# Host-turned input, keys before queries in the first mixer, and earlier loads of the second layer's keys and gains

**Profile.** One profiled execution on the slowest core, in us unless ns is written; L12 is line 12 of the kernel. 1 busy time (PEld: TensorE's weight loads), 2 busy tenths in 40 slices (PEclk: granted clock), 3 DMA queues, 4 the chain that ended last, 5 costly groups with the idle time before them and its releaser, 6 DMA issues.

```text
span 709.9 us, 6160 instructions; the slowest of 8 cores (698.8 to 709.9 us)
## 1 busy us (share of the span) xinstructions
PE 498.4 (70%) x1885; PEld 260.2 (37%) x1885; DVE 378.6 (53%) x965; ACT 256.9 (36%) x709; POOL 172.4 (24%) x171
## 2 busy tenths in 40 slices
PE   4999999899959759676386396496666987533332
PEld 3787777875323223232132132132222634200000
DVE  4576555952383563653743843833434327838443
ACT  5476653143242333242333333423222341524222
POOL 1000000312415324234243143153320003243510
PEclk9999999987868868879889899799999876555555
DMA  9975746988999999999999999999999999999993
GB/s 261 335 246 169 237 177 214 314 278 262 300 343 327 337 330 338 341 340 335 337 335 325 345 320 343 340 326 341 337 329 342 327 319 337 342 334 343 335 341 120
DMA packets 28064, 218.32 MB, mean 308 GB/s; under 512 B 3200, under 2 KB 3584, under 8 KB 4480
## 3 DMA queue, kind: packets, MB, share of 16 engines
q0 software_dynamic: 23040, 167.78, 70.1%
q1 hardware_dynamic: 4896, 50.08, 21.4%
q10 hardware_dynamic: 96, 0.07, 0.0%
HBM read 217.79 MB, written 0.13 MB: 307 GB/s over the span
## 4 chain that ended last, share of the span: by engine, by line
DMA 38%; PE 37%; DVE 11%; issue 8%; ACT 5%; POOL 1%; SPq 0%; POOLq 0%; ACTq 0%; DVEq 0%
DMA slots<-uv,route 35%; PE ps_lg L1449 14%; PE ps_mm L1391 4%; PE ps_mm L1244 3%; DMA ring<-w 3%; PE ps_mm L1251 2%; PE ps_mm L1259 2%; ACT L737 1%; PE ps_mm L1402 1%; PE ps_lg L1444 1%; DVE product L1092 1%; ACT diag L741 1%; POOL slots L577 1%; PE ps_lg L1336 1%; DVE route L1065 1%
## 5 line engine op out<-in xcount | busy, mean ns | idle before, releaser
L1449 PE MATMUL ps_lg<-slots,diag 128*128 128x512 f32 x512 | 273.3, 680 | 117.7 <-ACT diag L741 117.7
L1092 DVE SCALAR_TENSOR_TENSOR product<-slots,h_rows 128x1024 bf16<-128x1024 f32 x160 | 194.1, 1225 | 238.5 <-DMA slots<-uv,route 236.1
L577 POOL DMA_INDIRECT slots<-uv,route x160 | 168.0, 1050 | 455.8 <-PE ps_lg L1449 262.9
L1449 PEld LDWEIGHTS ps_lg<-slots,diag 128*128 128x128 f32 x512 | 102.8, 213 | 286.7 <-ACT diag L741 187.8
L737 ACT ACTIVATE gates<-dots 128x1 f32<-128x1 f32 x160 | 31.9, 200 | 253.4 <-DVE product L1092 253.3
L1444 PE MATMUL ps_lg<-slots,diag 128*32 128x256 f32 x256 | 32.2, 616 | 61.1 <-ACT diag L741 56.8
L741 ACT ACTIVATE diag<-cf,gates 128x128 f32<-128x128 f32 (+1 forms) x160 | 61.7, 385 | 5.2
L891 DVE TENSOR_TENSOR w_lo<-ring,w_hi 128x1024 fp32r<-128x1024 f32 x32 | 37.6, 1221 | 21.7 <-ACT w_hi L607 21.7
L738 ACT ACTIVATE gates<-gates,route 128x1 f32<-128x1 f32 x160 | 47.1, 294 | 5.2
L1444 PEld LDWEIGHTS ps_lg<-slots,diag 128*32 128x32 f32 x256 | 7.1, 140 | 87.0 <-ACT diag L741 80.0
L607 ACT ACTIVATE w_hi<-ring 128x1024 fp32r<-128x1024 f32 x32 | 32.0, 1052 | 14.3 <-DMA ring<-w 14.3
(11 more groups left out here) (204 smaller groups left out, 474.8 us busy)
## 6 DMA issues: line engine op xcount, KB each, us to landing
ring<-w SPq DMA_DIRECT2D x15, 2048.0 KB, 13.6
ring_behind<-w SPq DMA_DIRECT2D x4, 2048.0 KB, 28.5
slots<-uv,route POOLq DMA_INDIRECT x160
ring<-w SPq DMA_DIRECT2D x2, 1024.0 KB, 11.5
slots<-w SPq DMA_DIRECT2D x1, 2048.0 KB, 10.7
keys<-keys_t SPq DMA_DIRECT2D x2, 1024.0 KB, 20.3
gain<-gains SPq DMA_DIRECT2D x2, 512.0 KB, 30.2
route<-masks SPq DMA_DIRECT2D x1, 640.0 KB, 20.9
```

The source lines that it names most:

```text
L577: pool.indirect_dma_start(out=slots[:, s * 2 * D:(s + 1) * 2 * D], out_offset=None, in_=uv[l], in_offset=bass.IndirectOffsetOnAxis(ap=idx[ ...
L1092: dve.scalar_tensor_tensor(out=product[:, k % 2, :], in0=slot(i)[0], scalar=1.0, in1=h_rows[:], op0=ALU.mult, op1=ALU.mult, accum_out=dots ...
L1449: ins = pe.matmul(ps_lg[:, half, :], diag[:, i % DIAGS, :], slot(i)[1][:, half * COLS:(half + 1) * COLS], start=(k == 0), stop=(k == PICKS ...
```

**Old kernel.**

| | before |
|---|---|
| time, median of 3 runs | 705.5 us (705.3 to 707.09) |
| the profiled execution: its own time | 711.89 us |
| its span (slowest core; the cores 698.8 to 709.9) | 709.9 us |
| PE busy | 498.4 us (70%) |
| DVE busy | 378.6 us (53%) |
| ACT busy | 256.9 us (36%) |
| chain that ended last, by engine | DMA 38%, PE 37%, DVE 11%, issue 8%, ACT 5% |
| moved by DMA | 218.32 MB, mean 308 GB/s, of it 167.78 MB by the gathers' queue (q0) |

**Computes.**

```python
def rmsnorm(x, g):
    return x * rsqrt(mean(x * x, axis=-1) + EPS) * g

def mixer_fox_diff(h, w_in, f_bias, lam_vecs, subln_gain, w_out, lam_init, cos, sin):   # layer 0
    qa, ka, va, fa, qd, kd, vd = split(h @ w_in)        # fa: 8 gate columns; the others 512 each
    log_f = log_sigmoid(fa + f_bias)
    out_a = forgetting_attention(qa, ka, va, log_f)     # needs cumsum(log_f)
    qd, kd = apply_partial_rope(qd), apply_partial_rope(kd)
    out_b = rmsnorm(differential_attention(qd, kd, vd, lam)) * (1.0 - lam_init)
    return concatenate([out_a, out_b]) @ w_out

def peer_ffn(h, w_q, sub_keys, u, v):                   # after the mixer of each layer
    q = (h @ w_q).reshape(128, 8, 2, 128)
    s = einsum('phcd,hckd->phck', q, sub_keys)
    # the 16 best of 128 + 128 keys, then the 16 best of 16 x 16 pairs: 16 experts per head and token
    g = softmax(top_s)
    act = gelu(einsum('phkd,pd->phk', u[experts], h))
    return einsum('phk,phkd->pd', g * act, v[experts])

def reference(x, ...):                                  # x: (1, 256, 1024), two layers
    for l in range(2):
        x = x + mixer[l](rmsnorm(x, norm_mix[l]))       # layer 1: sliding-window attention
        x = x + peer_ffn(rmsnorm(x, norm_ffn[l]), ...)
    return rmsnorm(x, norm_final)
```

**Modification.** The host passes a turned copy of x beside x, so the transposes of x drop out; VectorE only multiplies by the norm's gain. The keys' block comes first (KD, VD, QD, ...), KD and VD are loaded in quarters, and TensorE computes a quarter for both row tiles before it goes to the next. The gates are computed with 32 weight columns instead of 128, in four partial sums, which a second small product (`fT`) folds and turns. `keys` has a place per layer: layer 1's keys are loaded behind the block out 0 of layer 0, and its gain ahead of the last query block of layer 0. The scratch for dynamic DMAs is set to 8192.

```diff
-QD, KD, VD, QF, KF, VF = range(6)
+KD, VD, QD, QF, KF, VF = range(6)
+SCRATCH = 8192
-HALVED = [BLOCK["in", 0, 0]]
+PIECEWISE = [KD, VD]
-H_SPLIT = [(0, tt, half) for tt in range(2) for half in range(2)]
+H_SPLIT = [(0, tt, half) for half in range(2) for tt in range(TT)]
...
-FIRST = split(0) + [("root",)] + split(1) + [("in", QD, 0)] + split(2) + [("in", KD, 0), ("in", KD, 1)] + split(3)
-FIRST += [("f",), ("in", VD, 0), ("in", VD, 1)] + split(4) + [("in", QF, 0), ("cum",), ("T", QD, 0), ("T", KD, 0), ("T", KD, 1)]
-FIRST += [("begin", KF, 0), ("step", 0)] + split(5, 0) + [("in", KF, 0), ("step", 1)] + split(5, 1)
-FIRST += [("T", QF, 0), ("begin", KF, 1), ("step", 2), ("T", KF, 0)] + split(5, 2) + [("in", KF, 1), ("step", 3)] + split(5, 3)
+FIRST = [("squares",)] + split(1, 0) + [("root",)] + split(1, 1) + [("in", KD, 0), ("in", KD, 1), ("rope", KD, 0)] + split(1, 2)
+FIRST += [("rope", KD, 1)] + split(1, 3) + [("in", VD, 0)] + split(2, 0) + [("in", VD, 1)] + split(2, 1) + [("lam",)] + split(2, 2, 3)
+FIRST += [("f",)] + split(3, 0) + [("in", QD, 0), ("T", KD, 0), ("T", KD, 1), ("rope", QD, 0)] + split(3, 1) + [("fT",)] + split(3, 2, 3)
+FIRST += split(4, 0) + [("in", QF, 0), ("T", QD, 0)] + split(4, 1) + [("begin", KF, 0), ("abs",)] + split(4, 2) + [("logs",), ("step", 0)]
+FIRST += split(4, 3) + [("in", KF, 0), ("log",), ("T", QF, 0), ("step", 1)] + split(5, 0) + [("cum",), ("begin", KF, 1), ("step", 2)]
+FIRST += split(5, 1) + [("T", KF, 0)] + split(5, 2) + [("in", KF, 1), ("step", 3)] + split(5, 3)
...
-        keys = sb("keys", [P, LISTS, KEYS])
+        keys = sb("keys", [P, DEPTH, LISTS, KEYS])
...
-            for n in range(2):
-                load_block(n)
+                if n in PIECEWISE:
+                    for q in range(QUARTERS):
+                        if n == KD and q % 2 == 0:
+                            load_turned(q // 2)
+                        cols = slice(q * C * COLS // QUARTERS, (q + 1) * C * COLS // QUARTERS)
+                        sp.dma_start(block_place(n)[:, cols], w[n][:, cols])\
+                            .then_inc(w_piece[n, q] if q < QUARTERS - 1 else w_full[PLACE[n]], 16)
+                    return
+            load_block(0)
+            sp.dma_start(xo[:], x[0:P, :]).then_inc(x_in[0], 16)
+            sp.dma_start(x_rest, x[P:T, :]).then_inc(x_in[1], 16)
+            load_block(1)
             sp.dma_start(wf_s, w_f).then_inc(gates_in, 16)
             sp.dma_start(masks_in, masks).then_inc(mixer_in, 16)
             load_block(2)
+            load_block(3)
             sp.dma_start(scan_s, scan).then_inc(scan_in, 16)
+            load_block(4)
             load_gain(0)
-            for n in LOAD_ORDER[3:LATE_BLOCK]:
+            for n in LOAD_ORDER[5:LATE_BLOCK]:
+                if n == BLOCK["pq", 0, 3]:
+                    sp.wait_ge(mix_turned, 1)
+                    load_gain(1)
                 load_block(n)
+                if n == BLOCK["out", 0, 0]:
+                    sp.dma_start(keys[:, 1], keys_t[1]).then_inc(keys_late, 16)
...
             for n in LOAD_ORDER[LATE_BLOCK:]:
-                if n == BLOCK["pq", 1, 0]:
-                    sp.wait_ge(mm_done, J["sc", 0, PEER_HEADS - 1] + 1)
-                    sp.dma_start(keys[:], keys_t[1]).then_inc(keys_in, 16)
-                    load_gain(1)
                 load_block(n)
...
+            def both_rows(b):
+                banks = [bank_of("in", b, tt) for tt in range(TT)]
+                for q in range(QUARTERS):
+                    for tt in range(TT):
+                        ins = project(b, tt, banks[tt], range(q * C // QUARTERS, (q + 1) * C // QUARTERS))
+                        if q == QUARTERS - 1:
+                            ins.then_inc(mm_done, 1)
...
             def gates():
                 pe.wait_ge(gates_in, 16)
+                pe.wait_ge(h_t_ready, 2 * TT)
                 bank = bank_of("f")
+                for c in range(C):
+                    j = c % COPIES
+                    ins = pe.matmul(bank[j * OWN:(j + 1) * OWN, 0:T], wf_s[:, c, :], h_t[:, :, c, :], start=(c < COPIES),
+                                    stop=(c >= C - COPIES))
+                ins.then_inc(mm_done, 1)
+
+            def turn_gates():
+                pe.wait_ge(mm_out, J["f",] + 1)
+                pe.wait_ge(fold_ready, 1)
+                bank = bank_of("fT")
                 for tt in range(TT):
-                    for c in range(C):
-                        ins = pe.matmul(bank[:, tt * P:(tt + 1) * P], h_t[:, c, tt * P:(tt + 1) * P], wf_s[:, c, :],
-                                        start=(c == 0), stop=(c == C - 1))
+                    ins = pe.matmul(bank[:, tt * P:(tt + 1) * P], f_parts[:, tt * P:(tt + 1) * P], fold[:], start=True, stop=True)
                 ins.then_inc(mm_done, 1)
...
             pe.wait_ge(consts_in, 16)
-            for tt in range(TT):
-                pe.wait_ge(x_in[tt], 16)
-                for half in range(2):
-                    turn_x(0, tt, half, (xo, x_rest)[tt])
...
-    nc = bacc.Bacc("TRN2", target_bir_lowering=False, num_devices=CORES)
+    nc = bacc.Bacc("TRN2", target_bir_lowering=False, num_devices=CORES, dynamic_dma_scratch_size=SCRATCH)
```

More of the change, by code:

```diff
@@ L122 @@
 DIAGS = 8
-TURNS = [(0, tt, half) for tt in range(TT) for half in range(2)]
+TURNS = list(H_SPLIT)
 TURNS += [(k, 0, half) for k in range(1, 2 * DEPTH) for half in range(2)]
@@ L171 @@
 BANKS = 3
-JOBS = [job for job in FIRST if job[0] in ("in", "T", "f", "cum") or job == ("mixT", 0)]
+JOBS = [job for job in FIRST if job[0] in ("in", "T", "f", "fT", "cum") or job == ("mixT", 0)]
 JOBS += [("out", 0, half) for half in range(2)]
@@ L348, in trunk @@
         x_rest = part(D)
-        both_rows = part(2 * COLS)
-        qk = {(QD, 0): both_rows[:, 0:COLS], (KD, 0): both_rows[:, COLS:], (KD, 1): part(COLS)}
+        qk = {(QD, 0): part(COLS), (KD, 0): part(COLS), (KD, 1): part(COLS)}
         qk |= {(QF, 0): part(COLS), (KF, 0): part(COLS), (KF, 1): part(COLS)}
@@ L354, in trunk @@
         masks_in = part(CM_COLS)
-        wf_s = part(C, P)
+        wf_s, f_parts = part(C, OWN), part(T)
         gate_z, gate_a, gate_e, gate_l = (part(TT, P) for _ in range(4))
@@ L373, in trunk @@
         sc = part(LISTS, KEYS)
-        pq_t = h_t[:, :, P:T]
+        pq_t = h_t[:, 1]
         sc2 = part(2, KEYS)
@@ L402, in trunk @@
         x_in = [sem(f"x_in{tt}") for tt in range(TT)]
+        x_t_in = [sem(f"x_t_in{half}") for half in range(2)]
         consts_in = sem("consts_in")
@@ L410, in trunk @@
         keys_in = sem("keys_in")
+        keys_late = sem("keys_late")
         zeroed = sem("zeroed")
         fold_ready = sem("fold_ready")
-        w_half = sem("w_half")
+        w_piece = {(b, q): sem(f"w_piece{b}_{q}") for b in PIECEWISE for q in range(QUARTERS - 1)}
         w_full = [sem(f"w_full{s}") for s in range(RING + HI_RING + 1)]
@@ L509, in load_gain, with load_turned @@
                 sp.dma_start(gain[:, place, :], gains[k].partition_broadcast(P)).then_inc(gain_in[place], 16)
+            def load_turned(half):
+                sp.dma_start(h_t[:, :, 4 * half:4 * half + 4, :].rearrange("p a c t -> p a (c t)"),
+                             x_t[half].rearrange("p (a n) -> p a n", a=TT)).then_inc(x_t_in[half], 16)
             def load_block(n):
@@ L516, in load_block @@
                     sp.wait_ge(mm_done, LAST_USE[BEFORE[n]] + 1)
[L517 to L520, removed]
-            for n in range(2):
-                load_block(n)
+                if n in PIECEWISE:
[6 more added lines that the diff above has]
+                    return
+                sp.dma_start(block_place(n), w[n]).then_inc(w_full[PLACE[n]], 16)
+            load_block(0)
+            sp.dma_start(xo[:], x[0:P, :]).then_inc(x_in[0], 16)
+            sp.dma_start(x_rest, x[P:T, :]).then_inc(x_in[1], 16)
+            load_block(1)
             sp.dma_start(wf_s, w_f).then_inc(gates_in, 16)
@@ L601, in bank_of @@
                     return ps_tr[:, job[2], :]
+                if job[:2] == ("in", VD):
+                    return ps_lg[:, job[2], :]
                 if job == VALUES:
@@ L623, in split_hi @@
                 n = BLOCK[SPLIT[m]]
-                if q == 0 and n in HALVED:
-                    act.wait_ge(w_half, 16)
-                elif q == (QUARTERS // 2 if n in HALVED else 0):
+                if n in PIECEWISE and q < QUARTERS - 1:
+                    act.wait_ge(w_piece[n, q], 16)
+                elif n in PIECEWISE or q == 0:
                     act.wait_ge(w_full[PLACE[n]], 16 * LOADS[n])
@@ L641, in take_rows @@
                 bank = bank_of("in", b, tt)
-                if b == QD:
+                if (b, tt) == (KD, 0):
                     act.wait_ge(rstd_ready, 1)
@@ L753, in x_rows_new, with row_squares @@
                 return [lambda half=half: act.wait_ge(x_new, 2 * l + half + 1) for half in range(2)]
-            for tt in range(TT):
-                act.wait_ge(x_in[tt], 16)
```

(104 more changed lines are left out.)

17 lines of the change are left out of this document (8 added, 9 removed).

**Predicted.** It took TensorE to bound the first mixer and DMA traffic, about 335 GB/s, everything from the first gathers on. 705.5 less 5.5 (mixer) less 3 (layer 1's moved loads, net) gave 697.0 us, range 691.0 to 704.0.

**Effect.** The kernel needs nearly the same time, 0.41% more.

| | before | changed |
|---|---|---|
| time, median of 8 runs each | 705.4 us | 708.79 us |
| ratio, changed to before | | 1.0041, 95% interval 1.0024 to 1.0058 |
| the profiled execution: its time, its span | 711.89, 709.9 us | 706.94, 704.9 us |
| PE busy | 498.4 us | 471.0 us |

The change is 0.4% slower, 2.9 us by the ratio, where 8.5 us less was forecast.

The account below looks back on a forecast made before the run.

Parts of the forecast that it names:

- 5.5 us shorter: First mixer up to the first gathers: ends 5.5 us earlier, from 4.5 and 2.7 us gained less 1.7 us of waits.
- The earlier start: Start of the first mixer: products begin near 10.5, not 13.79, and the same 72 matmuls are done about 4.5 us earlier.
- the smaller gates: Gates in the first mixer: their 3.73 us shrink to about 1 us, 2.7 us gained.
- The 1.7 us given back for waits on ScalarE's and VectorE's splits: First mixer, around QD and QF: blocks come just in time, so waits on splits cost 1.7 us of the gain.
- reordered splits that leave TensorE waiting: First mixer: TensorE waits on reordered splits, so the gain is smaller; called likelier than the slower ending, no chance of its own.
- The bytes moved out of the full stretch: Layer 1's keys and gain, 1.57 MB, leave the DMA-bound time from the first gathers on: 4.7 us at 334 GB/s.
- the 1.6 us given back to layer 0's gathers: Layer 0's last query blocks: the gain (0.52 MB) loads beside them while DMA is already full, costing 1.6 us; net 3.
- The way to end slower: Gathers: smaller scratch holds fewer in flight, DMA runs dry, 0.15 us each of 160, 24 us, giving 721; slower overall 0.07.

**Why the prediction was wrong.**

It forecast 697.0 us, 8.5 us less; the changed kernel took 2.9 us more. The main cause: the first mixer was forecast 5.5 us shorter and became 6.3 us longer, because the reordered job list put the gates' logarithms, with two table loads, on ScalarE ahead of a split of weights that TensorE needed first. With one job moved, the split of the last quarter of the block KF (the keys of the forgetting attention) put ahead of the gates' logarithms, the first gather started at 129.0 us and not at 134.9, 5.9 us of the 6.3.

- **The earlier start (forecast 4.5 us, and 2.7 us for the smaller gates): right.** Products began at 11.55, forecast 10.5, but the first 72 of them were done 4.5 us earlier (30.23, before 34.77, core 6), and the gates then held TensorE 1.0 us and not 3.5. The product of QD took 0.9 us longer in its new place, so gates, QD, KD and VD were done at 43.29 instead of 49.40, 6.1 us ahead of the kernel before, where the two terms make 7.2.
- **The 1.7 us given back for waits on ScalarE's and VectorE's splits: the step that failed.** It was put around QD and QF, where the waits in the trace were only 0.2 to 0.3 us each. The larger ones came later, at KF: 1.56 us ahead of its second quarter, and 3.38 us ahead of its last, in the attention steps, which the prediction took over unchanged though the diff moves the gates' exponential, logarithm and cumulated sum into them. TensorE waited the 3.38 us because ScalarE first did a chain of exponential, table load, logarithm, table load and step 0's exponentials (56.41 to 60.78). Steps 0 and 1 lay 9.4 us apart on the mean of the eight cores, with the split moved 4.3: 5.1 us for this one place, 3.4 of waiting and 1.7 that go with the lower clock behind it (on core 6, at a granted clock of 0.57 for 5 us, 5.7 us). The prediction did name reordered splits that leave TensorE waiting, but only as a way to a smaller gain, not to a loss.
- **The second wait, 2.3 us ahead of step 4,** where the kernel before has one of 0.69 us, used up most of what was left of the lead; on five of eight cores a lower clock behind it cost 1.7 us more (steps 4 and 5 lay 7.05 us apart, before 5.37). With the cumulated gates (VectorE's operand copies, 2.45 us, and a product of TensorE's) moved behind step 2 as well, this wait was 0.6 us shorter, but step 4 began only 0.2 us earlier and the clock stayed up; with both moves the kernel was faster than the one before, at a ratio of 0.9955 (0.9923 to 0.9987), while on the same chip the changed kernel was at 1.0099. What the other 1.7 us of this wait hang on was not tried; the trace has the copies and two splits ahead of the maximum that ScalarE waits for.
- **The bytes moved out of the full stretch (forecast 4.7 us gained): right; the 1.6 us given back to layer 0's gathers: not resolved.** From the 128th gather to the end the three profiles with layer 1's keys and gain loaded where they were took 183.2, 182.2 and 182.5 us, the five with the moved loads 176.6 to 179.0, mean 177.5: 5.1 us gained, about half of it before layer 1's first gather and half behind it. Gathers 1 to 128 took 390.3 and 392.1 us on the means of the same groups: 1.8 us given back, but the single profiles scatter from 389.4 to 394.0. Net 3.3 us. The times alone do not settle this part: with the moved loads alone the ratio was 0.998 (0.9924 to 1.0035).
- **The way to end slower (a smaller scratch that starves the gathers): not seen.** Gathers that had a free slot were still issued with gaps of 0.30 us, the kernel before with the smaller scratch and the moved loads was at most 0.4% slower by its interval, and the DMA engines stayed at 0.99 of their time.

The sum with the measured terms is 6.3 - 3.3 = 3.0 us slower, against 2.9 us measured. That it comes so close is luck: the two pairs of profiles alone give 0.6 us less and 7.2 us more for the changed kernel.

The page "ScalarE: Activation LUTs" of the Trainium skill, section "What ACT_TABLE_LOAD costs", gives a load as about 1283 ns and a drain of about 1380 ns beside it, 2.66 us for each switch. The trace agrees with the first figure (1.28 us) and shows no second one here: the gates' exponential ended at 56.83, the load began at 56.84 and the logarithm at 58.14. An estimate from the page's figure is that the two switches hold ScalarE 5.3 us; the rows show 2.6.

**What to carry to other kernels.**

When engines share one list of jobs, a lead won at the start is only worth what the tightest place behind it lets through: after a reordering, walk each helper engine's list and ask what now stands between a product's operand and the product, table loads and small vector chains above all. Put the job that TensorE needs next ahead of the one that a later stage needs. A wait costs more than its length where the clock falls behind it, here 5.1 us on the mean for a wait of 3.4. And look at all cores before a cost is read from one: the same place cost 4.5 to 5.7 us on the eight cores of one execution.

**What the runs showed of the hardware.**

Behind a wait the granted clock fell to the lower level (1.2 GHz) on some cores and not on others. In the changed kernel TensorE waited 2.30 to 2.33 us ahead of step 4 on all eight cores; on five the work of the next step then took 7.02 to 7.07 us, on three 5.37 to 5.39. With the split moved, one core read a clock of 0.72 in the 5 us around this wait and another 1.00, there and in the 5 us behind, at the same wait (2.31 and 2.30 us) and the same busy time of TensorE (2.69 and 2.70 us of the 5). Behind waits of 1.70 us, on four cores, it did not fall. So the same program does not pay the same for the same wait, and the lower clock costs 1.7 us here where it comes. And the gathers' stage, with the same bytes to gather, differed between the two profiles of the changed kernel by 4.6 us (389.4 and 394.0 us), which is more than what the moved gain is seen to cost there.
